# Interleaving the first mixer's elementwise chain with a reordered input projection, and splitting the norms between the stages by token chunk

## What was changed

The input projection's steps run in another order (LoRA inputs, k, r, gMLP v, RWKV v, gMLP u), and the LoRA products, gates, decays, normalised keys and recurrence factors are issued between the steps on all engines. The first recurrence matrices are issued before the last step. Buffers are shared differently for it: four raw weight slots instead of six, and three rotating buffers for unmixed columns, all copied from PSUM by ScalarE. The gMLP spatial product moves into the recurrence's two chunk steps, the gate's product out of them. At each boundary, chunk 0 goes through post-norm, residual, pre-norm, transposes and split while chunk 1 follows one step behind; filler products (`keep_busy`) that stood ahead of both chunks now stand between them. The dense layer's down step finishes chunk 0 first. The final norm goes by chunk, and its last part and the output's write by half rows.

```diff
@@ -435,8 +432,9 @@
 
         def pe_norm(pe, k, before=0, after=0):
 
-            keep_busy(pe, 3, before)
-            for c in range(NC):
+            for c in range(NC):
+                if c or k == 0:
+                    keep_busy(pe, 3, before if c else 4)
...
+        def act_boundary(act, order, k, dst=None):
+
             for c in range(NC):
                 act.wait_ge(y_done, 2 * k + c + 1)
-                order.mark(act.activation(xs[:, c, :].rearrange("p (a n) -> p a n", a=2),
+                order.then(act.activation(xs[:, c, :].rearrange("p (a n) -> p a n", a=2),
...
+                                          accum_out=out_sumsq[:, c:c + 1]))
+                act.activation(out_rms[:, c:c + 1], out_sumsq[:, c:c + 1], ACT.Sqrt, scale=1.0 / D, bias=eps_col)\
+                    .then_inc(out_root, 1)
+                act_norm(act, order, k + 1, c)
+            if dst is not None:
+                act_xn_high(act, k + 1, dst)
...
+        def dve_boundary(dve, order, k, gain, dst=None, between=None):
+
+            for c in range(NC):
+                dve.wait_ge(out_root, 2 * k + c + 1)
+                order.then(dve.reciprocal(out_rstd[:, c:c + 1], out_rms[:, c:c + 1]))
+                if c == 0:
+                    dve.wait_ge(s_gain, 16 * (k + 1))
                 order.then(dve.scalar_tensor_tensor(
                     xs[:, c, :].rearrange("p (a n) -> p a n", a=2), ps[:, 4 + 2 * c:6 + 2 * c, :],
-                    rstd[:, c:c + 1], gain_rows[:, :].rearrange("p (a n) -> p a n", a=2), ALU.mult, ALU.mult))
+                    out_rstd[:, c:c + 1], gain_rows[:, :].rearrange("p (a n) -> p a n", a=2), ALU.mult, ALU.mult))
                 dve.tensor_tensor(x_rows[:, c, :], x_rows[:, c, :], xs[:, c, :], ALU.add).then_inc(x_ready, 1)
+                if c == 1:
+                    dve_xn(dve, k + 1, gain, 0)
+                dve_scale(dve, order, k + 1, c)
+                if c == 0 and between:
+                    between()
+            if dst is not None:
+                dve_xn_low(dve, k + 1, dst, 0)
+            dve_xn(dve, k + 1, gain, 1)
+            if dst is not None:
+                dve_xn_low(dve, k + 1, dst, 1)
...
+        IN_RAW = 4
+        MIX0_OUT = (3, 2)
+        IN_ORDER = (6, 2, 3, 0, 1, 9, 10, 4, 5, 7, 8)
+        IN_BANK = (0, 1, 2, 3, 0, 4, 4, 0, 1, 0, 1)
+        IN_MIXED = (0, 1, 2, 3, 4, 7, 8)
+        IN_FREED = {4: 1, 7: 5, 8: 5, 9: 6, 10: 7}
...
+            def in_step(n):
                 pe.wait_ge(in_lo, n + 1)
+                if n in IN_FREED:
+                    pe.wait_ge(praw_ready, IN_FREED[n])
...
+            in_step(0)
+            in_step(1)
             pe.wait_ge(s_b2, 16 * 8)
             pe.wait_ge(lora_act, 1)
...
+            lora_products()
+            in_step(2)
+            pe.wait_ge(gates_ready, 1)
...
+                last = pe.matmul(ps[:, 4 + i // 2, (i % 2) * T:(i % 2) * T + T],
+                                 lora_g[:, i * P:(i + 1) * P], pm[:, 13, :], start=True, stop=True)
+            last.then_inc(bg_done, 1)
+            in_step(3)
+            pe.wait_ge(gates_ready, 2)
             pe.wait_ge(kksq_ready, 1)
-            head_rows(pe, kp, 6).then_inc(sums_done, 1)
...
-            keep_busy(pe, 7, 7)
+            head_rows(pe, knorm, 6).then_inc(sums_done, 1)
+            in_step(4)
+            pe.wait_ge(gate_copied, 1)
+            in_step(5)
             pe.wait_ge(wide_ready, 1)
             spread(pe, flat(knorm), 6).then_inc(spread_done, 1)
...
+            in_step(6)
+            in_step(7)
+            in_step(8)
+            in_step(9)
+            pe.wait_ge(in_act, 2)
+            pe.wait_ge(mixed, 7)
+            for c in range(NC):
+                for i in range(WT):
+                    last = pe.transpose(ps[:, 4 + c, i * P:(i + 1) * P], pm[:, 8 + i, c * P:(c + 1) * P], ident)
+                last.then_inc(rows_done, 1)
 
             pe.wait_ge(ab_ready, 1)
...
                 last.then_inc(mat_done, 1)
...
+            in_step(10)
+            pe.wait_ge(in_act, 4)
+
+            def bk_rows():
+                pe.wait_ge(mat_ready, 4)
+                for n, src in enumerate((bt, kt)):
...
                     last.then_inc(w_done, 1)
-                if lev < 4:
-                    more_mats(2 * lev)
+                if lev == 1:
+                    bk_rows()
+                else:
+                    more_mats(2 * lev - 3)
...
-                    more_mats(2 * lev + 1)
+                more_mats(2 * lev - 2)
 
...
+                pe.wait_ge(ws_ready, 1)
+                pe.wait_ge(gv_ready, 1)
+                pe.matmul(ps[:, 6 + c, :], const("one")[0:1, :], bs_row[0:1, :], start=True, stop=False)
...
+            for n in range(9):
+                if n:
+                    act.wait_ge(in_done, n)
+                    if n - 1 in IN_MIXED:
+                        m = IN_MIXED.index(n - 1)
+                        if m > 2:
+                            act.wait_ge(mixed, m - 2)
+                        act.activation(praw[m % 3], ps[:, IN_BANK[n - 1], :].rearrange("p (a n) -> p a n", a=2),
+                                       ACT.Copy).then_inc(praw_ready, 1)
+                    if n + 2 < IN_STEPS:
+                        in_high(act, n + 2)
...
+                if n == 2:
+                    act.wait_ge(lora_done, 1)
+                    sigmoids(sig_w, 4, "w0")
+                    act.wait_ge(lora_done, 2)
+                    sigmoids(gate_a, 6, "a0")
+                if n == 3:
+                    act.wait_ge(bg_done, 1)
+                    act.activation(gate, ps[:, 4:6, :].rearrange("p b (a n) -> p (b a) n", a=2), ACT.Copy)\
+                        .then_inc(gate_copied, 1)
+                if n == 4:
+                    act.wait_ge(sums_done, 1)
+                    act.activation(k_norm, ps[:, 6, 0:NC * NH], ACT.Sqrt).then_inc(knorm_ready, 1)
+                    act.wait_ge(cs_ready, 1)
+                    act.activation(e_prev, csm, ACT.Exp, scale=-K_DECAY).then_inc(exps_ready, 1)
+                    order.then(act.activation(e_inv, csc, ACT.Exp, scale=K_DECAY))
+                    act.nop().then_inc(exps_ready, 1)
+                    act.activation(e_dec, csc, ACT.Exp, scale=-K_DECAY).then_inc(exps_ready, 1)
+                    act.wait_ge(half_ready, 1)
+                    act.activation(state_scale, state_scale, ACT.Exp, scale=-K_DECAY).then_inc(scale_ready, 1)
+                    widen(act, k_norm, knorm, 1)
+                if n == 6:
+                    act_angles(act)
+                if n == 7:
+                    for c in range(NC):
+                        act.activation(v_rows[:, c, :], ps[:, 4 + c, :], ACT.Gelu_apprx_tanh).then_inc(in_act, 1)
+                if n == 8:
+                    act.wait_ge(gv_stats, 1)
+                    act.activation(bn2[:, :, 1], bn2[:, :, 1], ACT.Sqrt, bias=eps_col).then_inc(gv_root, 1)
+            act.wait_ge(in_done, 9)
...
+            mix(0, lora_mixed)
+            in_low(dve, 3)
...
+            mix(1)
+            in_low(dve, 4)
+
+            mix(2)
+            order.then(dve.tensor_tensor(kk, k_cols, along(vec("k_k"), T), ALU.mult))
+            dve.tensor_tensor(knorm, kk, kk, ALU.mult).then_inc(kksq_ready, 1)
+            in_low(dve, 5)
+            dve.wait_ge(gates_ready, 1)
+            for i in range(WT):
+                for c in range(NC):
+                    s = slice(c * P, (c + 1) * P)
+                    order.mark(dve.tensor_tensor_scan(cs[:, i, s], const("one")[:, 0:1].broadcast_to([P, P]),
+                                                      sig_w[:, i, s], 0.0, ALU.mult, ALU.add))
...
+            dve.tensor_tensor(state_scale, half_sum[:, :, 0], half_sum[:, :, 1], ALU.add).then_inc(half_ready, 1)
+            in_low(dve, 6)
+
+            dve.wait_ge(knorm_ready, 1)
+            order.then(dve.tensor_scalar(k_norm, k_norm, 1e-12, None, ALU.max))
+            dve.reciprocal(k_norm, k_norm).then_inc(inv_ready, 1)
+            mix(4)
+            in_low(dve, 7)
+            dve.wait_ge(gates_ready, 2)
+            for i in range(WT):
+                order.mark(dve.tensor_scalar(kp[:, i, :], gate_a[:, i, :], -1.0, vec("k_a")[:, i:i + 1],
+                                             ALU.add, ALU.mult))
+            order.join()
+            order.then(dve.scalar_tensor_tensor(kp, kp, 1.0, k_cols, ALU.add, ALU.mult))
+
+            dve.wait_ge(in_done, 6)
+            in_low(dve, 8)
+            dve_angles(dve, order)
+            dve.wait_ge(spread_done, 1)
+            order.then(dve.tensor_tensor(kk, kk, ps[:, 6:8, :].rearrange("p b (a n) -> p (b a) n", a=2), ALU.mult))
+            order.mark(dve.tensor_tensor(bt, kk, gate_a, ALU.mult))
+            dve.wait_ge(exps_ready, 3)
+            order.then(dve.scalar_tensor_tensor(ar[:, :, :, 0, :], by_chunk(kk), -1.0, by_chunk(e_prev),
+                                                ALU.mult, ALU.mult))
```

(118 more changed lines are left out.)

418 lines of the change are left out of this document (163 added, 255 removed).

## The program it belongs to

```python
def even_layer(x, norm_pre_mix, w_in, rwkv_p, gmlp_p, w_out, norm_post_mix, norm_pre_ffn, ffn_p, norm_post_ffn):
    p = rms_norm(x, norm_pre_mix) @ w_in          # 1024 -> 2816 columns
    ya = rwkv7_mix(p[..., :A_IN], *rwkv_p)        # first 1792 columns: r, k, v and three LoRA inputs
    yb = gmlp_mix(p[..., A_IN:], *gmlp_p)         # last 1024 columns: u, v
    y = jnp.concatenate([ya, yb], axis=-1) @ w_out
    x = x + rms_norm(y, norm_post_mix)
    x = x + rms_norm(swiglu(rms_norm(x, norm_pre_ffn), *ffn_p), norm_post_ffn)
    return x
# odd_layer: the same frame around S5 and Mamba-2, then a top-2-of-8 expert SwiGLU

def rwkv7_mix(p, mu, w0, w2, a0, a2, g2, k_k, k_a, r_k, ln_w, ln_b):
    p = p + (token_shift(p) - p) * mu
    r, k, v, xw, xa, xg = split(p)
    w = -softplus(-(w0 + tanh(xw) @ w2)) - 0.5
    decay = exp(-exp(w)); a = sigmoid(a0 + xa @ a2); g = sigmoid(xg) @ g2
    kk = heads(k * k_k); kk = kk / maximum(norm(kk), 1e-12)
    k = heads(k * (1.0 + (a - 1.0) * k_a))
    y = scan over tokens of: S = S*decay + (S @ -kk) (kk*a)^T + v k^T; y_t = S @ r_t
    y = layer_norm(y, ln_w, ln_b) + sum(r * k * r_k) * v
    return y * g
```

## Where the time went without the edit

| | |
|---|---|
| time, median of 3 runs | 1664.82 us (1664.19 to 1665.92) |
| profiled execution, its own time | 1663.52 us, span 1661.6 us |
| TensorE matmul busy | 1596.3 us (96% of the span) |
| VectorE, ScalarE, GpSimd busy | 1276.3, 941.6, 144.8 us |
| input projection of the first mixer (trace) | 20.34 to 83.70 us |
| first recurrence matrices begin (trace) | 109.15 us |

### Its profile

One profiled execution on the slowest core, in us unless ns is written; L12 is line 12 of the kernel. 1 busy time (PEld: TensorE's weight loads), 2 busy tenths in 40 slices (PEclk: granted clock), 3 DMA queues, 4 the chain that ended last, 5 costly groups with the idle time before them and its releaser, 6 DMA issues.

```text
span 1661.6 us, 23796 instructions
## 1 busy us (share of the span) xinstructions
PE 1596.3 (96%) x9254; PEld 1312.8 (79%) x9254; DVE 1276.3 (77%) x1057; ACT 941.6 (57%) x742; POOL 144.8 (9%) x91
## 2 busy tenths in 40 slices
PE   8977999999999799999999999999999999999996
PEld 6956669899687547888888888888888888888885
DVE  5684257754358746898888888888888888888887
ACT  4431144333202133777777777777777777777775
POOL 0110049400024201000000000000000000000000
PEclk9977999999999898999999999999999999999998
DMA  9030065656303043999999999999999999999993
GB/s 358 1 115 4 21 229 170 196 183 182 110 1 127 1 163 139 370 370 326 353 379 333 369 370 326 364 369 332 370 368 324 373 367 324 372 368 325 371 369 105
DMA packets 189350, 427.69 MB, mean 257 GB/s; under 512 B 6897, under 2 KB 49009, under 8 KB 174962
## 3 DMA queue, kind: packets, MB, share of 16 engines
q1 hardware_dynamic: 188434, 424.28, 71.4%
q0 software_dynamic: 576, 2.10, 0.3%
q10 hardware_dynamic: 288, 0.59, 0.1%
HBM read 425.89 MB, written 1.05 MB: 257 GB/s over the span
## 4 chain that ended last, share of the span: by engine, by line
PE 87%; DVE 8%; issue 2%; ACT 1%; DMA 0%; DVEq 0%; ACTq 0%
PE ps L1949 37%; PE ps L1941 18%; PE ps L1204 7%; PE ps L1398 3%; PE ps L455 3%; PE ps L1192 3%; PE ps L545 3%; PE ps L1910 2%; PE ps L1926 2%; PE ps L434 1%; PE ps L553 1%; DVE ring L1641 1%; PE ps L1426 1%; PE ps L1917 1%; PE ps L1919 1%
## 5 line engine op out<-in xcount | busy, mean ns | idle before, releaser
L1827 DVE TENSOR_TENSOR split<-ring,split 128x2048 fp32r<-128x2048 f32 x339 | 775.2, 2290 | 119.2 <-ACT split L1821 118.7
L1821 ACT ACTIVATE split<-ring 128x2048 fp32r<-128x2048 f32 x339 | 649.6, 1919 | 253.9 <-PE ps L1949 156.7
L1949 PE MATMUL ps<-split,xg_parts 128*128 128x512 f32 x2688 | 635.2, 392 | 1.4 <-DVE xg_parts L2109 0.6
L1949 PEld LDWEIGHTS ps<-split,xg_parts 128*128 128x128 f32 x2688 | 500.5, 188 | 106.7 <-issue 5.1
L1941 PE MATMUL ps<-split,ht_parts 128*128 128x512 f32 x1344 | 316.5, 391 | 0.0
L1941 PEld LDWEIGHTS ps<-split,ht_parts 128*128 128x128 f32 x1344 | 250.7, 188 | 51.1
L1165 DVE TENSOR_TENSOR split<-ring,split 128x2048 fp32r<-128x2048 f32 x33 | 92.3, 2801 | 62.1 <-ACT split L1160 62.1
L1204 PEld LDWEIGHTS ps<-xn_parts,split 128*128 128x128 f32 x1056 | 127.9, 192 | 2.4 <-DVE xn_parts L428 1.5
L1204 PE MATMUL ps<-xn_parts,split 128*128 128x256 f32 x1056 | 128.5, 283 | 0.7 <-DVE xn_parts L428 0.7
L1160 ACT ACTIVATE split<-ring 128x2048 fp32r<-128x2048 f32 x33 | 63.2, 1915 | 113.2 <-PE ps L1204 76.1
L434 PE MATMUL ps<-consts 128*128 128x512 f32 (+1 forms) x240 | 86.4, 518 | 7.3 <-DMA vecs<-vecs_dram 7.3
(11 more groups left out here) (394 smaller groups left out, 1275.3 us busy)
## 6 DMA issues: line engine op xcount, KB each, us to landing
ring<-l_moe_w_gate_dram SPq DMA_DIRECT2D x114, 1024.0 KB, 5.2
ring<-l_moe_w_up_dram SPq DMA_DIRECT2D x113, 1024.0 KB, 5.3
ring<-l_moe_w_down_dram SPq DMA_DIRECT2D x112, 1024.0 KB, 5.3
ring<-l_w_in_dram SPq DMA_DIRECT2D x19, 1024.0 KB, 9.0
ring<-l_ffn_w_gate_dram SPq DMA_DIRECT2D x11, 1024.0 KB, 5.1
ring<-l_ffn_w_up_dram SPq DMA_DIRECT2D x11, 1024.0 KB, 5.2
ring<-l_ffn_w_down_dram SPq DMA_DIRECT2D x11, 1024.0 KB, 4.9
ring<-l_w_out_dram SPq DMA_DIRECT2D x4, 2048.0 KB, 11.4
```

The lines of the kernel that those rows point to most:

```text
L1821: act.activation(split[:, n % 3, 0, :], raw, ACT.Copy).then_inc(hi_ready, 1)
L1827: dve.tensor_tensor(split[:, n % 3, 1, :], raw, split[:, n % 3, 0, :].bitcast(F32), ALU.subtract).then_inc(lo_ready, 1)
L1949: last = pe.matmul(ps[:, 2 + 2 * (u % 2) + (kind == "up"), :], xg_parts[:, a, 4 * half + j, :], w[:, b, j, :], start=half == j == a == b == 0,
```

## On the chip

The edit hardly moved the run time (-0.45%).

The change made the kernel faster by 8.0 us where 28 were forecast: 1656.87 us (1653.37 to 1658.66) against 1664.82 us (1663.24 to 1666.21), a ratio of 0.9955 (95% interval 0.9943 to 0.9966). The span of the profiled execution went from 1661.6 to 1653.9 us.

What follows compares the result with a forecast made beforehand. It took TensorE's projection, then VectorE's work behind it, as the first mixer's limits, overlapped to end near 95 us. 20 - 2 + 8 + 2.5 = 28.5 us saved gave 1636.5 us, between 1626 and 1647 us.

Steps and rivals of the forecast that it cites:

- the small terms: Outside the interleaving: three boundaries were to give 8 us and the end's last row passes 2.5 us.
- the 18 us that the interleaving was to give: First mixer: first level 20 us sooner, less about 2 us returned by work moved into later levels and the recurrence.
- The reading of the kernel before: First mixer before the change: TensorE sets the pace to 83.70 us with the input projection, then VectorE does.
- The experts did pass on what they were given: Experts: TensorE stays the limit there, so the summed gain of 28.5 us passes on whole.
- The first level 20 us sooner: First mixer, inversion: VectorE's moved work runs under the projection, so the first level starts at 102 us instead of 121.98 us.
- end near 95 us without a stall: Interleaved projection: VectorE's some 37 us of old work and about 30 us moved in were to finish near 95 us.
- About 2 us of that return: First mixer, later levels and recurrence: two matrix groups and the spatial product now run there, costing about 2 us.
- The boundaries: Three stage boundaries: with chunk 0 ahead, one chunk's scaling, add, Square and evictions leave the chain, 8 us in all.
- 3 us each: Per boundary: about 3 us leave the chain; fillers between the chunks may hide or eat some.
- The end: Kernel's end: the last two row passes, 1.21 us each, become half passes behind one chunk only, 2.5 us less.

## Looking back

### Why the prediction was wrong

The main cause: interleaving the projection brought the levels (the steps of small products that invert the recurrence matrices) 9.3 us forward (121.98 to 112.67 us), and the stretch from there to the output projection grew by 9.6 us, so the output projection began at 189.84 us instead of 189.59 us. The gain that can be measured comes from the norms split by chunk: with them alone on the old mixer the kernel took 1658.5 us, with the whole change 1656.9 us, before 1664.8 us. The forecast was 1636.5 us, by 20 us from an earlier first level, 2 us returned, 8 us from three boundaries and 2.5 us at the end (28.5 us, which would be 1636.3 us).

**What held.** The kernel did become faster, but by the small terms: of the 18 us that the interleaving was to give, 1.6 us came by the medians, which can't be told from nothing, and the norms by themselves gave 6 to 7 of their 10.5 us. The reading of the kernel before was right: TensorE sets the pace through the projection (busy for all of its 63.4 us), and VectorE behind it (24.7 of 25.5 us). The experts did pass on what they were given: from the first expert product to the end 1011.2 us before and 1010.1 us after.

**"The first level 20 us sooner" failed: it came 9.3 us sooner.** The forecast added VectorE's 37 us of old and 30 us of moved work and let it end near 95 us without a stall (from 20.3 us on, 67 us would end at 87 us), with the first level 7 us later. The work was not undercounted: VectorE was busy for 63.4 us up to its last token-shift mixing, which ended at 100.9 us. What failed is the overlap: VectorE's moved work can't be spread evenly. In the first steps VectorE had to wait for TensorE's next step and ScalarE's copy of it (3.7, 1.6 and 3.7 us between 24 and 42 us); from 60 us on it waited only for ScalarE inside the angles (2.2 us), and TensorE, busy without a break up to 80 us, waited for it, 4.8 and 6.9 us. Behind VectorE's last mixing TensorE still had 10.9 us of work to do (transposes, matrices, the last step) before the first level. Three pieces on VectorE's chain made it longer than it had to be:

- The angles for the second layer's rotations, 7.3 us from 71.0 to 78.3 us with the wait for ScalarE in them, cost nothing before, when VectorE had slack. Moving them into the recurrence brought the first level to 105.9 us and the kernel to 1650.3 us, 6.6 us less.
- An instruction on two elements took 2.68 us instead of 0.16 us beside GpSimd's memset of the matrices. With the same value computed by `scalar_tensor_tensor` instead of `tensor_scalar` it took 0.15 us, the first level came at 109.9 us, 2.8 us sooner, and the kernel took 1654.1 us; in the profiled execution only 0.2 us of this reached the output projection.
- A split (the subtraction that leaves the low part of a weight block), 2.29 us elsewhere, took 4.57 us beside GpSimd's product of r and the decays. This is read from the trace alone; it wasn't tried.

If they add, they are 6.7 + 2.8 + 2.3 = 11.8 us, about the 10.7 us by which the forecast of 102 us was missed; the two runs that took one piece away each moved the first level, the three together weren't tried. On the last two the Trainium skill, SBUF — State Buffer, section "Who interferes with whom", says that a VectorE instruction with two SBUF inputs contends with a GpSimd instruction that reads SBUF but not with one that only writes it, and that `tensor_scalar` can take the port pair that VectorE shares with GpSimd. The traces agree: the split with two inputs stalled beside GpSimd's product; beside the memset the `tensor_scalar` stalled for 2.5 us while `tensor_tensor` instructions of 0.69 and 1.23 us kept their length, and so did the `scalar_tensor_tensor` of 0.15 us.

**"About 2 us of that return" failed: 9.6 us did.** The forecast named two matrix groups and the gMLP's spatial product, gave no working for the 2 us, and did not name the bonus head sums (the products that sum r times k times r_k over each head). The moved work now stands on TensorE's own path: the bonus head sums took 3.64 us inside the last merge of the inversion, where before the same eight products took 1.78 us in the recurrence; the gMLP product 4.00 and 2.14 us in the two chunk steps, where the gate's product had taken 3.29 us. These alone are 4.7 us more in the traces; two more matrix groups (eight instead of six) and eight transposes (1.02 us) came into the stretch as well. TensorE was busy for 62.0 us of this stretch, 54.7 us before. Before, up to the first recurrence product and from there on (window, length, busy of TensorE's matmuls, its weight loads, VectorE, ScalarE and GpSimd, then the granted clock and DMA):

```profile
121.92:162.69 40.77, 30.79 (x1298) 26.48 (x1297) 19.55 (x42) 6.25 (x14) 1.72 (x3) 0.71 0.04 12
162.69:189.42 26.73, 23.90 (x200) 21.16 (x201) 2.13 (x4) 3.41 (x5) 0.00 (x0) 0.88 0.01 1
```

After the change the two busy times are 34.57 and 27.47 us, at 0.82 and 0.77. Busy time times mean granted clock is thus some 43 us before and 49 to 50 us after, an estimate from these rows: 6 to 7 us of work at the full clock were added, not 2. The idle time of TensorE in the stretch grew as well, from 12.8 to 15.0 us; the longest pause, 3.7 us in the first level, is ended by nothing that the trace shows. Moving the gMLP product and the head sums to the late places without interleaving lengthened the stretch from 69.2 to 75.9 us and the kernel from 1658.5 to 1662.0 us, so such places do cost.

That isn't the whole story. With these products reduced to one 128-column piece each in the changed kernel the time stayed (1657.1 us): TensorE's granted clock was 0.72 and 0.61 instead of 0.82 and 0.77 up to the first recurrence product and behind it, and it was busy for 63.3 us (by the same estimate some 42 to 43 us of work). Identical instructions took 58.4, 62.0 and 67.6 us of TensorE's time there in three profiled executions of kernels that differ elsewhere. As each kernel was profiled once, and the five executions of the changed kernel alone lie between 1653.4 and 1658.7 us, it isn't shown whether the clock goes with the kernel or with the execution. With fillers (products of no use that keep TensorE busy) ahead of the stretch (1654.5 us) and in the waits of the levels (1658.2 us) the profiled executions showed 80.9 and 80.4 us for it, against 77.0 us by the same windows; the first of these was the longest of its four executions. What holds the clock down there stays open, and with it how much of the 9.6 us a better placing alone would return.

**The boundaries: near 8 us in sum, but not 3 us each.** That 3.4 - 4.3 + 7.7 = 6.8 us comes near the forecast is luck, as one of the three lost. They gave 3.4 us at the dense layer. At the second mixer they lost: from the start of the dense layer to the second mixer's first product it took 4.3 us longer. Of that, 2.0 us are the boundary itself: the second chunk was scaled at 435.5 us, but the fillers between the chunks ran until 438.45 us. The other 2.3 us are in the dense layer; there TensorE waited 3.0 us for one split by VectorE, while GpSimd was building the rotation tables, where before it had waited 1.6 us in all, and it was busy for 188.6 us instead of 187.7 us. The forecast named the fillers and gave them no number. Taking them out is no remedy: that boundary got 2.0 us shorter, the second mixer 3.1 us longer, and the kernel took 1661.8 us. The way to the experts gave 7.7 us, more than forecast: the two scalings took 3.83 us of the chain beside GpSimd's memsets, and only one of 1.53 us is left on it, and the router's products took 4.00 us instead of 6.63 us; without the fillers between the chunks they took 6.63 us again.

**The end: 2.5 us forecast, about 1.1 us had.** The two chunks come out of the last products only 1.5 us apart, so the first can hardly run ahead, and each half pass costs 0.69 to 0.77 us where a whole one cost 1.22 to 1.30 us.

### What to carry to other kernels

When work is laid under another engine's stretch, don't add up busy times over the whole stretch: go step by step, because an engine that has to wait for the other's results early is overfull late, and any unrelated work on it there (here 7.3 us for a later layer) comes straight off the gain. Look also at where the displaced work lands, and price it by the clock that the rows of that place show. And when a tiny instruction shows the length of a large one, look at what GpSimd does in the same microsecond; the form of the instruction can be worth more than its size.

### What the hardware showed that was not expected

- Beside two memsets of GpSimd (6.96 us together) VectorE's instruction on two elements stalled for 2.5 us in one form and not at all in another (2.68 and 0.15 us).
- In the stretch of small products, TensorE's granted clock isn't the same from one profiled execution to the next although the instructions are: 0.66 to 0.85 on average up to the recurrence, in kernels that differ elsewhere. In one execution less work there came with a lower clock (0.72 and 0.61 against 0.82 and 0.77), and in one a gap filled so that the clock stood at 0.97 was followed by 0.72 in the next 10 us.
- The fillers of 6.2 to 6.6 us between the chunks of a boundary pay in the stage behind it: without them the second mixer's clock was 0.94 instead of 0.96, and it took 178.9 us instead of 175.8 us; the kernel took 1661.8 us instead of 1656.9 us.
